# A decoder layer on eight cores: convolution groups moved out of the GLU blocks, beside four edits of queues and engines

## The chip, the cores and the metric

The kernel runs on all 8 cores of one Trainium2 chip (two dies of four cores). No core waits for another. The metric is the device time in microseconds of the slowest core. A core's engines are TensorE (PE in the profile; PEld is its weight load), VectorE (DVE), ScalarE (ACT), GpSimd (POOL) and SyncE (SP). GpSimd and SyncE do little but issue DMAs, each in its own order.

## The reference, cut to what matters

One step of a decoder layer for a prompt of 8192 tokens and for 128 short samples. Each core has ten tiles of 128 tokens: one that overlaps the core before it, eight of its own, and one of samples. What bears on the change is the front of the layer:

```python
mod = jnp.dot(jax.nn.silu(c), w_ada) + b_ada
sh1, sc1, g1, sh2, sc2, g2 = jnp.split(mod[:, None, :], 6, axis=-1)
u = layer_norm(x) * (1 + sc1) + sh1
proj = jnp.dot(u, w_in)
q, k, v, glu_a, glu_b, gate_a, gate_b = jnp.split(proj, SPLITS, axis=-1)
...
glu = glu_a * jax.nn.sigmoid(glu_b)
conv_in = jnp.concatenate([conv_prev, glu], axis=1)
conv = jax.nn.silu(layer_norm(causal_depthwise(conv_in, w_dw, b_dw), cn_gain, cn_bias))
merged = jax.nn.sigmoid(gate_a) * jnp.dot(attn, w_br_attn) + jax.nn.sigmoid(gate_b) * jnp.dot(conv, w_br_conv)
```

Attention, the merge, two layer norms and a SwiGLU feed-forward follow. The GLU outputs of the last positions are returned too (`cnew`).

## The kernel before

All instructions stand in an order written out by hand, one program for each engine, with semaphores between them.

**Load and turn.** SP loads ten tiles of x (`xs`, 1 MB each, two buffers), with four small constant loads behind the second. For each tile VectorE takes statistics (`stat`), ScalarE writes the normalized tile (`z0`), TensorE turns it, and both copy it to `uT`. Between the tiles TensorE computes the adaLN columns (`ada_cols`, line 656) from weights in `ring`, four slots that GpSimd fills; a slot is filled again when TensorE has released it. VectorE then multiplies `uT` by the scale.

**GLU blocks.** There are eight units `i8` of 256 columns (value and gate), each in three chunks of tokens. Units 0, 1, 2, 4 and 6 (`UNSHIFTED`) are multiplied before the adaLN shift is known; their raw sums go to `rawG`, and a correction `corr` is added later (`fix`, lines 1339 and 1341). Units 3, 5 and 7 are multiplied after the shift; these are the three GLU blocks that stand in TensorE's order from 217 us. For every unit in turn ScalarE takes the sigmoid (`sgt`, line 1126) and VectorE multiplies (`glu`, lines 1390 to 1405): the bf16 product goes to `glS` and the last chunk in f32 to `gf`, which has two buffers. SP writes `glS` to `gluD` in DRAM, waits until it has landed, reads it back in another layout into `XP` (four reads, 512 rows of 592 B), and then writes `gf` to `cnew`. VectorE may write `gf` of unit i only when `cnew` of unit i - 2 has landed. TensorE's results lie in eight banks, taken in turn; a bank is free when its reader has read it.

**Convolution groups.** The causal convolution is 32 groups of 32 channels. For group g VectorE builds a block matrix (`block`, line 1411, 128x1152) into one of three `blk` buffers, TensorE does 18 small matmuls (lines 761 and 762), ScalarE copies to `Y` and squares, VectorE adds both to running sums (`sums`, lines 1420 and 1421). `blk` of group g + 3 can be built once group g's matmuls are done. The table `CONV_AT` says behind which chunk the groups stand. At places of k and q VectorE does the rotary products (`rope`) of chunk c first, and then the sums and builds of the groups behind chunk c - 1.

**v, k, first q.** TensorE then multiplies v (ten tiles), k and the first quarter of q (three chunks each), with groups between, and the attention follows. GpSimd's order of loads has one wait that matters here: ahead of v's weights it waits for `gf` of unit 6 and then loads the second part of the convolution state into `XP` (line 472).

Of the kernel before, what the change touches and what calls it, by code (L numbers as in the profile page):

```python
# [6 lines left out]
F32 = mybir.dt.float32  # L7
# [5 lines left out]
D = 2048  # L13
# [33 lines left out]
def glu_order():  # L47
# [7 lines left out]
NG = 32  # L55
CONV_AT = {("glu", 5, 1): (0,), ("glu", 5, 2): (1, 2), ("glu", 7, 0): (3, 4), ("glu", 7, 1): (5, 6), ("glu", 7, 2): (7, 8),
           ("v", 1): (9, 10), ("v", 3): (11, 12), ("v", 5): (13, 14), ("v", 7): (15, 16), ("v", 9): (17, 18),
           ("k", 0): (19, 20), ("k", 1): (21, 22, 23), ("k", 2): (24, 25), ("q", 0): (26, 27), ("q", 1): (28, 29), ("q", 2): (30, 31)}
EARLY = {("glu", 3): (2, 0), ("glu", 5): (2, 1), ("glu", 7): (2, 2), ("v",): (2, 3), ("k",): (2, 4), ("q", 0): (2, 5)}
# [153 lines left out]
def emit(nc, at, bank, final):  # L213
# [51 lines left out]
    with ExitStack() as st:  # L265
# [18 lines left out]
        cb_out, cv_in = [landed(f"cb{i}_out") for i in range(3)], landed("cv_in")  # L284
        xs_in = [landed(f"xs{i}_in") for i in range(2)]
        row_out = landed("row_out")
# [27 lines left out]
        def small(name, shape, dt=F32):  # L314
# [58 lines left out]
        raw = [place(f"raw{i}", [128, 2, 1152], F32, RAW + 9216 * i) for i in range(2)]  # L373
        xs = [place(f"xs{i}", [128, D], F32, YO + 8192 * i) for i in range(2)]
        sgt = [place(f"sgt{i}", [128, 416], F32, QO + 1664 * i) for i in range(2)]
        home = {0: place("home0", [128, 4096], BF16, QO + 6656), 1: place("home1", [128, 4096], BF16, YO + 16384), 2: place("home2", [128, 4096], BF16, YO),
                4: place("home4", [128, 4096], BF16, YO + 8192), 6: place("home6", [128, 4096], BF16, GLU + 9472)}
# [121 lines left out]
        def sp_program(e):  # L499
# [3 lines left out]
            for t in range(10):  # L503
                if t >= 2:
                    sp.wait_ge(act_done, ("z", t - 2))
                    sp.wait_ge(xs_in[t % 2], t - 2)
                xs_in[t % 2].up(e.dma_start(out=xs[t % 2][:], in_=xin[t]), t)
                if t == 1:
                    const_in.up(e.dma_start(out=flg[:], in_=flagd))
                    const_in.up(e.dma_start(out=onesq[:], in_=onesd))  # L510
                    const_in.up(e.dma_start(out=cvT[:], in_=cvd.rearrange("p (i w) -> p i w", w=3)))
                    const_in.up(e.dma_start(out=sink[:], in_=sinkd.rearrange("p (i w) -> p i w", w=4)), "all")
            rope_in.up(e.dma_start(out=identf[:], in_=identd))

            for i8 in range(8):
                sp.wait_ge(dve_done, ("gf", i8))
                glu_out[i8 % 4].up(e.dma_start(out=gluD[i8], in_=glS[i8 % 4][:]), i8)
                if i8 >= 2:
                    sp.wait_ge(xp_in[i8 % 2], i8 - 2)
                sp.wait_ge(glu_out[i8 % 4], i8)  # L520
                if i8 == 2:
                    sp.wait_ge(pe_done, ("cor", 6))
                if i8 == 5:
                    sp.wait_ge(dve_done, ("gf", 6))
                for q in range(4):
                    xp_in[i8 % 2].up(e.dma_start(out=XP[32 * q:32 * q + 32, 4 * i8:4 * i8 + 4, 128:424],
                                                 in_=gluD[i8, :, q, :].rearrange("(h c) n -> c h n", h=4)), i8)
                gf_out[i8 % 2].up(e.dma_start(out=cnew[i8], in_=gf[i8 % 2][:, 128:384]), i8)
                if i8 == 2:
                    rope_in.up(e.dma_start(out=rcos[:], in_=ropec))  # L530
                    rope_in.up(e.dma_start(out=rsin[:], in_=ropes), "all")
# [528 lines left out]
        def act_program(e):  # L1060
# [9 lines left out]
            def z0(t):  # L1070
                act.wait_ge(dve_done, ("aggr", t))
                act.go(e.activation(out=rstd0[:, t % 2:t % 2 + 1], in_=mv[:, 1:2], func=AF.Sqrt, bias=eps_t[:, 0:1], scale=1.0), ("root", t))
                act.wait_ge(dve_done, ("nmr", t))
                if t >= 2:
                    act.wait_ge(pe_done, ("T0", t - 2))
                act.go(e.activation(out=zt0[t % 2][:], in_=xs[t % 2][:], func=AF.Identity, bias=nmr0[:, t % 2:t % 2 + 1], scale=rstd0[:, t % 2:t % 2 + 1]), ("z", t))

# [33 lines left out]
            for kind, *a in glu_order():  # L1111
                i8, c = a
                lo, hi = GCH[c]
                k = GIDX[(i8, c)]
                u = ("glu", i8, c, 1)
                if i8 in UNSHIFTED:
                    u = ("done", i8, c, 1)
                    act.wait_ge(dve_done, ("fix", i8))
                    p = rawG[i8][:, 1, lo - 96:hi - 96]
                else:  # L1120
                    p = psum(u)
                if k == 0:
# [153 lines left out]
        def dve_program(e):  # L1276
# [23 lines left out]
            def stat(t):  # L1300
                dve.wait_ge(xs_in[t % 2], t)
                dve.fence()
                for c in range(4):
                    dve.go(e.bn_stats(out=stats[:, c, :], in_=xs[t % 2][:, c * 512:(c + 1) * 512]))
                dve.step(e.bn_aggr(out=mv[:], in_=stats[:]), ("aggr", t))
# [26 lines left out]
            def fix(i):  # L1332

                dve.wait_ge(act_done, ("rawG", i))
                dve.fence()
                j = UNSHIFTED.index(i)
                for w in range(2):
                    x = rawG[i][:, w, 0:1056]
                    dve.go(e.tensor_scalar(out=x, in0=x, scalar1=corr[:, j, w, 0:1], scalar2=None, op0=ALU.add))
                    v = rawG[i][:, w, 1056:1184].rearrange("p (t s) -> p t s", s=16)  # L1340
                    dve.go(e.tensor_tensor(out=v, in0=v, in1=corr[:, j, w, 1:17].unsqueeze(1).to_broadcast([128, 8, 16]), op=ALU.add), ("fix", i))
                dve.fence()

# [24 lines left out]
            for j, i in enumerate(UNSHIFTED):  # L1368
                p = psum(("cor", i))
                dve.go(e.tensor_copy(out=corr[:, j, :, :], in_=p[:, 0:64].rearrange("p (w c) -> p w c", w=2)[:, :, 0:17]), ("free", ("cor", i)))  # L1370
            shift(1)
            shift(2)
# [50 lines left out]
            def convs(*at):  # L1423
                for g in CONV_AT.get(at, ()):
                    sums(g)
                    if g + 3 < NG:
                        block(g + 3)

            def early(*key):
# [452 lines left out]
```

## Time and profile before

| | us |
|---|---|
| median of 3 runs (lowest, highest) | 2201.2 (2197.42, 2202.11) |
| the profiled execution | 2201.12 |
| its span on the slowest core (core 3) | 2199.6 |
| spans of the eight cores | 2189.8 to 2199.6 |
| TensorE busy | 1978.6 (90%) |
| VectorE busy | 809.4 (37%) |
| ScalarE busy | 450.5 (20%) |

The profile is one execution. Its page gives busy times; further views give the stretches of the span, the instructions of an engine in order of time with what ended the idle time ahead of each, the chain of work that ended last, and the DMA queues. "q1 hardware_dynamic" is SP's queue, "q0 software_dynamic" GpSimd's, which also turns f32 into bf16.

### The profile page before, as it was taken

The page shows a single profiled execution, that of the slowest core. Times are in us where ns is not written, and L with a number is a line of the kernel's source. Part 1 is how long each engine was busy: PE and PEld are TensorE (multiplying, and loading weights), DVE is VectorE, ACT ScalarE, POOL GpSimd, SP SyncE. Part 2 cuts the span into 40 slices and gives each one's busy share as a digit, 9 for nine tenths or more (in the row PEclk, how much of TensorE's full clock was granted, in tenths as well). Part 3 has the DMA queues.
Part 4 walks back from the last instruction along what each step waited for, and adds up shares of the span by engine and source line. Part 5 has one row for each costly group of instructions (what it writes and reads, how often), then busy time and mean ns, then how long its engine had stood idle before and what let it go on. Part 6 is the DMA issues. An engine that isn't in the chain of part 4 may idle for free.

```text
span 2199.6 us, 34175 instructions; the slowest of 8 cores (2189.8 to 2199.6 us)
## 1 busy us (share of the span) xinstructions
PE 1978.6 (90%) x14132; PEld 1156.9 (53%) x14132; DVE 809.4 (37%) x1542; ACT 450.5 (20%) x819; POOL 94.8 (4%) x174
## 2 busy tenths in 40 slices
PE   1279688778879999999999999999999999999997
PEld 1146366555556666664445666544666654566643
DVE  2440556667752212226871111233111123311178
ACT  2221122345553111112561000000000000000012
POOL 1000100000000000000000000000000000000000
PEclk9999789899999999999999999999999999999998
DMA  9978773457645465477354797333384323444432
GB/s 189 215 119 141 132 135 72 77 101 123 105 89 135 107 100 112 79 135 208 135 153 79 161 189 169 77 77 68 69 153 83 72 47 69 90 84 74 86 110 115
DMA packets 50840, 249.26 MB, mean 113 GB/s; under 512 B 10136, under 2 KB 19864, under 8 KB 23072
## 3 DMA queue, kind: packets, MB, share of 16 engines
q0 software_dynamic: 28320, 171.97, 44.5%
q1 hardware_dynamic: 22368, 75.12, 10.9%
q8 instruction: 114, 1.87, 0.3%
q14 instruction: 38, 0.31, 0.1%
HBM read 393.51 MB, written 30.88 MB: 193 GB/s over the span
## 4 chain that ended last, share of the span: by engine, by line
PE 75%; DVE 11%; DMA 7%; issue 3%; ACT 3%; SPq 0%; DVEq 0%; POOL 0%; ACTq 0%; POOLq 0%
PE quad L646 58%; PE quad L738 5%; PE quad L988 3%; PE quad L888 3%; DMA xs<-xin 3%; PE quad L761 1%; DVE tW L1610 1%; DMA ring<-wo 1%; PE quad L656 1%; DVE sx L1489 1%; DVE XR L1732 1%; ACT mergedT L1244 1%; DMA ring<-wa 1%; DMA cnew<-gf 1%; DVE tmp L1723 1%
## 5 line engine op out<-in xcount | busy, mean ns | idle before, releaser
L646 PE MATMUL quad<-mergedT,ring 128*128 128x384 bf16 x4224 | 692.4, 327 | 7.0 <-ACT mergedT L1244 6.0
L646 PEld LDWEIGHTS quad<-mergedT,ring 128*128 128x128 bf16 x4224 | 413.4, 98 | 282.7 <-issue 12.3
L646 PE MATMUL quad<-ring,hT 128*128 128x512 bf16 x1152 | 249.0, 379 | 0.0
L646 PE MATMUL quad<-uT,ring 128*128 128x384 bf16 x1344 | 220.4, 326 | 0.0
L646 PEld LDWEIGHTS quad<-ring,hT 128*128 128x128 bf16 x1152 | 112.7, 98 | 135.7
L646 PEld LDWEIGHTS quad<-uT,ring 128*128 128x128 bf16 x1344 | 131.4, 98 | 86.9
L1689 DVE TENSOR_TENSOR hT<-quad,tA 128x384 bf16<-128x384 f32 x66 | 36.8, 558 | 307.0 <-PE quad L646 300.3
L1689 DVE TENSOR_TENSOR hT<-quad,tB 128x384 bf16<-128x384 f32 x66 | 36.8, 557 | 299.3 <-PE quad L646 299.3
L1269 ACT ACTIVATE tA<-quad 128x384 f32<-128x384 f32 x66 | 32.5, 492 | 557.5 <-PE quad L646 557.5
L656 PE MATMUL quad<-csT,ring 128*128 128x17 bf16 x1536 | 46.7, 172 | 70.8 <-ACT uT L1081 46.9
L738 PE MATMUL quad<-uT,ring 128*128 128x384 bf16 (+2 forms) x480 | 92.4, 355 | 13.3 <-DVE glS L1394 7.2
L888 PE MATMUL quad<-uT,ring 128*128 128x384 bf16 x480 | 90.0, 339 | 7.9 <-DVE mod L1292 3.1
L1269 ACT ACTIVATE tB<-quad 128x384 f32<-128x384 f32 x66 | 32.5, 492 | 304.6 <-PE quad L646 304.6
L1203 ACT ACTIVATE sg<-quad 128x384 bf16<-128x384 f32 x84 | 40.5, 494 | 260.9 <-PE quad L646 260.9
L1714 DVE TENSOR_TENSOR tW<-quad,g2p 128x512 f32<-128x512 f32 x64 | 44.2, 691 | 132.1 <-PE quad L646 132.1
L449 POOL DMA_DIRECT2D ring<-w x71 | 37.6, 530 | 1144.4 <-PE quad L646 882.3
L988 PE MATMUL quad<-woR,mergedT 128*128 128x512 bf16 x360 | 80.6, 379 | 4.7 <-DVE tW L1659 1.9
L656 PEld LDWEIGHTS quad<-csT,ring 128*128 128x128 bf16 x1536 | 44.9, 98 | 76.0 <-issue 72.9
L738 PEld LDWEIGHTS quad<-uT,ring 128*128 128x128 bf16 x480 | 48.7, 104 | 52.8 <-issue 24.1
L1292 DVE TENSOR_TENSOR mod<-quad,bT 128x34 f32<-128x34 f32 x48 | 9.4, 195 | 175.1 <-PE quad L656 174.6
L761 PE MATMUL quad<-XP,blk 128*128 128x256 bf16 x288 | 47.8, 291 | 27.1 <-DVE blk L1411 27.1
L646 PE MATMUL quad<-convT,ring 128*128 128x384 bf16 x384 | 70.3, 326 | 0.0
(219 smaller groups left out, 2092.2 us busy)
## 6 DMA issues: line engine op xcount, KB each, us to landing
ring<-w POOLq DMA_DIRECT2D x71, 1024.0 KB, 8.8
ring<-wa POOLq DMA_DIRECT2D x48, 1024.0 KB, 16.2
ring<-wgt POOLq DMA_DIRECT2D x16, 1024.0 KB, 11.9
xs<-xin SPq DMA_DIRECT2D x10, 1024.0 KB, 14.5
XS<-xin SPq DMA_DIRECT2D x9, 1024.0 KB, 5.5
x1D<-XS SPq DMA_DIRECT2D x9, 1024.0 KB, 3.9
XR<-x1D SPq DMA_DIRECT2D x9, 1024.0 KB, 5.7
ring<-wbr POOLq DMA_DIRECT2D x8, 1024.0 KB, 8.3
```

The source lines that it names most:

```text
L449: ring_in[n % NRING].up(e.dma_start(out=ring[n % NRING][:], in_=src), n)
L646: ins = e.matmul(out, lhsT=lhsT, rhs=rhs, start=(i == 0), stop=(i == len(pairs) - 1))
L656: ins = e.matmul(p[:, jj * 32:jj * 32 + 17], lhsT=r[:, kc, jj * 128:(jj + 1) * 128], rhs=csT[:, kc, :], start=(kc == 0), stop=(kc == 15))
L738: ins = e.matmul(p[:, 0:hi - lo], lhsT=rv[:, kc, w * 128:(w + 1) * 128], rhs=uT[:, kc, lo:hi], start=(kc == 0), stop=(kc == 15))
L761: e.matmul(p[:, 0:256], lhsT=lhsT, rhs=XP[:, g, 160 + m:416 + m], start=(m == 0), stop=(m == 8), skip_group_check=True)
L888: ins = e.matmul(p[:, 0:384], lhsT=r[:, kc, w * 128:(w + 1) * 128], rhs=uT[:, kc, lo:hi], start=(kc == 0), stop=(kc == 15))
L988: ins = e.matmul(ps[b0 + n % 2], lhsT=mergedT[:, t, kc, :], rhs=r[:, (kc % 8) * 512:(kc % 8 + 1) * 512], start=(kc == 0), stop=(kc == 15))
L1203: act.go(e.activation(out=sg[j % 3][:, w, c * 384:(c + 1) * 384], in_=p[:, 0:384], func=AF.Sigmoid), ("free", u))
L1244: act.go(e.activation(out=mergedT[:, t, kc, :], in_=pv[:, k8, :], func=AF.Identity, bias=mod2[:, 0, kc, 0:1], scale=mod2[:, 1, kc, 0:1]), ...
L1269: act.go(e.activation(out=(tA if k % 2 == 0 else tB)[:], in_=p[:, 0:384], func=AF.Silu), ("free", u))
L1689: dve.go(e.tensor_tensor(out=hT[:, jj, c * 384:(c + 1) * 384], in0=p[:, 0:384], in1=(tA if k % 2 == 0 else tB)[:], op=ALU.mult), ("free", u))
L1714: dve.step(e.tensor_tensor(out=tW[:], in0=p[:], in1=(g2s if t == 8 else g2p)[:, cs], op=ALU.mult), ("free", u))
```

## The change

1. x has four buffers instead of two, and a load waits for the tile four back. The weights `home1` move to another place to make room.
2. In SP's order `cnew` of a unit stands right behind `gluD`, and the `XP` reads of a unit stand behind the writes of the next unit.
3. The 1056-wide adds of `fix` go from VectorE to ScalarE; VectorE keeps the two 128-wide ones.
4. The build of group g + 3 stands ahead of the sums of group g.
5. `CONV_AT` is new. Behind GLU blocks 5 and 7 stood nine groups, in v ten, in k seven, in the first q block six. Now four stand in block 7, ten in v, nine in k and nine in q.

```diff
-CONV_AT = {("glu", 5, 1): (0,), ("glu", 5, 2): (1, 2), ("glu", 7, 0): (3, 4), ("glu", 7, 1): (5, 6), ("glu", 7, 2): (7, 8),
-           ("v", 1): (9, 10), ("v", 3): (11, 12), ("v", 5): (13, 14), ("v", 7): (15, 16), ("v", 9): (17, 18),
-           ("k", 0): (19, 20), ("k", 1): (21, 22, 23), ("k", 2): (24, 25), ("q", 0): (26, 27), ("q", 1): (28, 29), ("q", 2): (30, 31)}
+CONV_AT = {("glu", 7, 0): (0,), ("glu", 7, 1): (1,), ("glu", 7, 2): (2, 3),
+           ("v", 1): (4, 5), ("v", 3): (6, 7), ("v", 5): (8, 9), ("v", 7): (10, 11), ("v", 9): (12, 13),
+           ("k", 0): (14, 15, 16), ("k", 1): (17, 18, 19), ("k", 2): (20, 21, 22), ("q", 0): (23, 24, 25), ("q", 1): (26, 27, 28), ("q", 2): (29, 30, 31)}
...
-        xs = [place(f"xs{i}", [128, D], F32, YO + 8192 * i) for i in range(2)]
+        xs = [place(f"xs{i}", [128, D], F32, YO + 8192 * i) for i in range(4)]
...
-                if t >= 2:
-                    sp.wait_ge(act_done, ("z", t - 2))
-                    sp.wait_ge(xs_in[t % 2], t - 2)
-                xs_in[t % 2].up(e.dma_start(out=xs[t % 2][:], in_=xin[t]), t)
+                if t >= 4:
+                    sp.wait_ge(act_done, ("z", t - 4))
+                    sp.wait_ge(xs_in[t % 4], t - 4)
+                xs_in[t % 4].up(e.dma_start(out=xs[t % 4][:], in_=xin[t]), t)
...
-            for i8 in range(8):
-                sp.wait_ge(dve_done, ("gf", i8))
-                glu_out[i8 % 4].up(e.dma_start(out=gluD[i8], in_=glS[i8 % 4][:]), i8)
-                if i8 >= 2:
-                    sp.wait_ge(xp_in[i8 % 2], i8 - 2)
-                sp.wait_ge(glu_out[i8 % 4], i8)
-                if i8 == 2:
+            for i8 in range(9):
+                if i8 < 8:
+                    sp.wait_ge(dve_done, ("gf", i8))
+                    glu_out[i8 % 4].up(e.dma_start(out=gluD[i8], in_=glS[i8 % 4][:]), i8)
+                    gf_out[i8 % 2].up(e.dma_start(out=cnew[i8], in_=gf[i8 % 2][:, 128:384]), i8)
+                if i8 == 0:
                     sp.wait_ge(pe_done, ("cor", 6))
-                if i8 == 5:
-                    sp.wait_ge(dve_done, ("gf", 6))
+                    continue
+                k = i8 - 1
+                if k >= 2:
+                    sp.wait_ge(xp_in[k % 2], k - 2)
+                sp.wait_ge(glu_out[k % 4], k)
...
-                gf_out[i8 % 2].up(e.dma_start(out=cnew[i8], in_=gf[i8 % 2][:, 128:384]), i8)
-                if i8 == 2:
+                if i8 == 3:
...
+                    if c == 0:
+                        act.wait_ge(dve_done, ("corr", i8))
+                        for w in (1, 0):
+                            x = rawG[i8][:, w, 0:1056]
+                            act.go(e.activation(out=x, in_=x, func=AF.Identity, bias=corr[:, UNSHIFTED.index(i8), w, 0:1], scale=1.0), ("fix", i8))
+                        act.fence()
...
-                    x = rawG[i][:, w, 0:1056]
-                    dve.go(e.tensor_scalar(out=x, in0=x, scalar1=corr[:, j, w, 0:1], scalar2=None, op0=ALU.add))
...
-                dve.fence()
+                dve.wait_ge(act_done, ("fix", i))
...
                 for g in CONV_AT.get(at, ()):
-                    sums(g)
                     if g + 3 < NG:
                         block(g + 3)
+                    sums(g)
```

Three places show it in the engines' own order. The first is SP's queue at the first GLU units; `gluD`, `cnew` and `XP` are the tensors named above. Before:

```order
L517 DMA gluD<-glS_76 128x1184
L526 DMA XP<-gluD 32x4x296 x4
L528 DMA cnew<-gf_125 128x256
L517 DMA gluD<-glS_77 128x1184
L526 DMA XP<-gluD 32x4x296 x4
L528 DMA cnew<-gf_126 128x256
L517 DMA gluD<-glS_78 128x1184
```

Now, in SP's queue at the same place:

```order
L518 DMA gluD<-glS_76 128x1184
L519 DMA cnew<-gf_127 128x256
L518 DMA gluD<-glS_77 128x1184
L519 DMA cnew<-gf_128 128x256
L528 DMA XP<-gluD 32x4x296 x4
L518 DMA gluD<-glS_78 128x1184
L519 DMA cnew<-gf_127 128x256
```

The write of `cnew` has moved ahead of the reads, and the reads of a unit behind the writes of the next.

The second is ScalarE at the first two units; `sgt` are the sigmoids. Before:

```order
L1109 ACTIVATE rawG_122<-quad 128x384 x4
L1126 ACTIVATE sgt_111<-rawG_118 128x416
L1126 ACTIVATE sgt_112<-rawG_118 128x384
L1126 ACTIVATE sgt_111<-rawG_118 128x384
L1126 ACTIVATE sgt_112<-rawG_119 128x416
L1126 ACTIVATE sgt_111<-rawG_119 128x384
```

Now, on ScalarE at the same place:

```order
L1110 ACTIVATE rawG_124<-quad 128x384 x4
L1123 ACTIVATE rawG_120<-rawG_120,corr 128x1056 x2
L1133 ACTIVATE sgt_113<-rawG_120 128x416
L1133 ACTIVATE sgt_114<-rawG_120 128x384
L1133 ACTIVATE sgt_113<-rawG_120 128x384
L1123 ACTIVATE rawG_121<-rawG_121,corr 128x1056 x2
L1133 ACTIVATE sgt_114<-rawG_121 128x416
```

Two adds now stand ahead of the three sigmoids of each unit that was multiplied early.

The third is VectorE at the second chunk of k; `rt` and `kT` are the rotary products. Before:

```order
L1463 TENSOR_TENSOR kT<-rt_127,rt_129 128x384
L1464 TENSOR_TENSOR kT<-rt_130,rt_128 128x384
L1420 TENSOR_TENSOR ysum<-ysum,Y 128x288
L1421 TENSOR_TENSOR ysq<-ysq,sq_101 128x288
L1411 TENSOR_TENSOR blk_88<-ids,wt 128x1152
L1420 TENSOR_TENSOR ysum<-ysum,Y 128x288
L1421 TENSOR_TENSOR ysq<-ysq,sq_100 128x288
L1411 TENSOR_TENSOR blk_89<-ids,wt 128x1152
```

Now, on VectorE at the same place:

```order
L1469 TENSOR_TENSOR kT<-rt_129,rt_131 128x384
L1470 TENSOR_TENSOR kT<-rt_132,rt_130 128x384
L1417 TENSOR_TENSOR blk_89<-ids,wt 128x1152
L1426 TENSOR_TENSOR ysum<-ysum,Y 128x288
L1427 TENSOR_TENSOR ysq<-ysq,sq_100 128x288
L1417 TENSOR_TENSOR blk_87<-ids,wt 128x1152
L1426 TENSOR_TENSOR ysum<-ysum,Y 128x288
L1427 TENSOR_TENSOR ysq<-ysq,sq_101 128x288
L1417 TENSOR_TENSOR blk_88<-ids,wt 128x1152
```

There are three builds behind the rotary products instead of two, and each stands ahead of the sums beside it.

## Rows read from the trace of the kernel before

**Rows 1.** Two stretches: us, busy of each engine (count), TensorE clock, DMA share, GB/s

```profile
217.00:319.00 102.00, 76.57 (x705) 47.82 (x706) 61.02 (x168) 21.03 (x43) 8.82 (x8) 0.83 0.70 129
...
350.60:421.60 71.00, 55.36 (x463) 36.03 (x460) 46.16 (x79) 12.27 (x27) 2.69 (x6) 0.90 0.33 66
```

**Rows 2.** TensorE's waits, 100 to 430 us: who, us in total, times, longest

```profile
PE quad L761 <- DVE blk L1411: 27.1, 7, 5.7
...
PE quad L738 <- DVE glS L1394: 7.2, 1, 7.2
PE quad L738 <- ACT sgt L1126: 5.2, 1, 5.2
```

**Rows 3.** Chain that ended last, in order of time: start, us, what

```profile
239.24 0.77 DVE rawG L1339
...
244.40 0.77 DVE rawG L1339
...
246.13 13.93 DMA gluD<-glS
```

**Rows 4.** VectorE's waits, 232 to 320 us

```profile
DVE gf L1401 <- DMA cnew<-gf: 24.2, 4, 11.2
```

**Rows 5.** VectorE in order of time: start, us, instruction, idle before and releaser

```profile
57.04 2.47 DVE L1304 BATCH_NORM_STATS2 stats<-xs 128x6 f32<-128x512 f32 x4 [6.09 <-DMA xs<-xin]
...
99.23 2.47 DVE L1304 BATCH_NORM_STATS2 stats<-xs 128x6 f32<-128x512 f32 x4 [6.52 <-DMA xs<-xin]
...
265.19 0.56 DVE L1401 TENSOR_TENSOR gf<-quad,sgt 128x384 f32<-128x384 f32 x1 [3.69 <-DMA cnew<-gf]
```

**Rows 6.** TensorE in order of time, 119 to 389 us

```profile
119.45 1.00 PE L656 MATMUL quad<-csT,ring 128*128 128x17 bf16 x32 [6.89 <-ACT uT L1081]
...
319.04 4.79 PE L646 MATMUL quad<-ring,uT 128*128 128x256 bf16 x32
...
365.10 0.27 PE L761 MATMUL quad<-XP,blk 128*128 128x256 bf16 x1
...
369.73 0.37 PE L761 MATMUL quad<-XP,blk 128*128 128x256 bf16 x1 [3.26 <-DVE blk L1411]
...
373.41 0.81 PE L738 MATMUL quad<-uT,ring 128*128 128x384 bf16 x4
...
383.90 0.37 PE L761 MATMUL quad<-XP,blk 128*128 128x256 bf16 x1 [5.13 <-DVE blk L1411]
...
388.22 1.00 PE L656 MATMUL quad<-csT,ring 128*128 128x17 bf16 x32
```

**Rows 7.** DMA queues, 25 to 30 us: packets, MB, share of 16 engines

```profile
q0 software_dynamic: 110, 0.77, 96.2%
q1 hardware_dynamic: 110, 0.03, 4.1%
```

**Rows 8.** DMA queues, 35 to 105 us

```profile
q0 software_dynamic: 1121, 8.16, 68.0%
q1 hardware_dynamic: 985, 7.10, 32.9%
```

**Rows 9.** DMA queues, 252 to 256 us

```profile
q0 software_dynamic: 87, 0.70, 92.7%
q1 hardware_dynamic: 85, 0.04, 8.2%
```

**Rows 10.** ScalarE's rows on tile zt: shortest, median, longest ns, first and last start

```profile
L1076 ACT ACTIVATE zt<-xs,nmr,rstd x10: 2093/2094/2096, 15.9 to 125.7; 128x2048 bf16<-128x2048 f32 x10
```

**Rows 11.** Groups by line, 217 to 319 us: busy us, mean ns, idle before

```profile
L1411 DVE TENSOR_TENSOR blk<-ids,wt 128x1152 bf16<-128x1152 bf16 x11 | 14.7, 1355 | 0.0
...
L1420 DVE TENSOR_TENSOR ysum<-ysum,Y 128x288 f32<-128x288 f32 x7 | 3.2, 458 | 0.2
```

**Rows 12.** GpSimd in order of time, the state load ahead of v's weights

```profile
296.88 1.02 POOL L472 DMA_DIRECT2D XP<-stTd x1 [54.81 <-DVE glS L1390]
```

**Rows 13.** DMA issues, 298.0 to 298.6 us, v's weights: KB, us to landing

```profile
ring<-w POOLq DMA_DIRECT2D x1, 1024.0 KB, 15.2
```

More of the change, by code:

```diff
@@ L284, in emit @@
         cb_out, cv_in = [landed(f"cb{i}_out") for i in range(3)], landed("cv_in")
-        xs_in = [landed(f"xs{i}_in") for i in range(2)]
+        xs_in = [landed(f"xs{i}_in") for i in range(4)]
         row_out = landed("row_out")
@@ L373, in emit @@
         raw = [place(f"raw{i}", [128, 2, 1152], F32, RAW + 9216 * i) for i in range(2)]
-        xs = [place(f"xs{i}", [128, D], F32, YO + 8192 * i) for i in range(2)]
+        xs = [place(f"xs{i}", [128, D], F32, YO + 8192 * i) for i in range(4)]
         sgt = [place(f"sgt{i}", [128, 416], F32, QO + 1664 * i) for i in range(2)]
-        home = {0: place("home0", [128, 4096], BF16, QO + 6656), 1: place("home1", [128, 4096], BF16, YO + 16384), 2: place("home2", [128, 4096], BF16, YO),
+        home = {0: place("home0", [128, 4096], BF16, QO + 6656), 1: place("home1", [128, 4096], BF16, GLU), 2: place("home2", [128, 4096], BF16, YO),
                 4: place("home4", [128, 4096], BF16, YO + 8192), 6: place("home6", [128, 4096], BF16, GLU + 9472)}
@@ L513, in sp_program @@
             rope_in.up(e.dma_start(out=identf[:], in_=identd))
-            for i8 in range(8):
-                sp.wait_ge(dve_done, ("gf", i8))
-                glu_out[i8 % 4].up(e.dma_start(out=gluD[i8], in_=glS[i8 % 4][:]), i8)
-                if i8 >= 2:
-                    sp.wait_ge(xp_in[i8 % 2], i8 - 2)
-                sp.wait_ge(glu_out[i8 % 4], i8)
-                if i8 == 2:
-                    sp.wait_ge(pe_done, ("cor", 6))
-                if i8 == 5:
-                    sp.wait_ge(dve_done, ("gf", 6))
+            for i8 in range(9):
[4 more added lines that the diff above has]
+                if i8 == 0:
+                    sp.wait_ge(pe_done, ("cor", 6))
+                    continue
[3 more added lines that the diff above has]
+                sp.wait_ge(glu_out[k % 4], k)
                 for q in range(4):
-                    xp_in[i8 % 2].up(e.dma_start(out=XP[32 * q:32 * q + 32, 4 * i8:4 * i8 + 4, 128:424],
-                                                 in_=gluD[i8, :, q, :].rearrange("(h c) n -> c h n", h=4)), i8)
-                gf_out[i8 % 2].up(e.dma_start(out=cnew[i8], in_=gf[i8 % 2][:, 128:384]), i8)
-                if i8 == 2:
+                    xp_in[k % 2].up(e.dma_start(out=XP[32 * q:32 * q + 32, 4 * k:4 * k + 4, 128:424],
+                                                in_=gluD[k, :, q, :].rearrange("(h c) n -> c h n", h=4)), k)
+                if i8 == 3:
                     rope_in.up(e.dma_start(out=rcos[:], in_=ropec))
@@ L1075, in z0 @@
                     act.wait_ge(pe_done, ("T0", t - 2))
-                act.go(e.activation(out=zt0[t % 2][:], in_=xs[t % 2][:], func=AF.Identity, bias=nmr0[:, t % 2:t % 2 + 1], scale=rstd0[:, t % 2:t % 2 + 1]), ("z", t))
+                act.go(e.activation(out=zt0[t % 2][:], in_=xs[t % 4][:], func=AF.Identity, bias=nmr0[:, t % 2:t % 2 + 1], scale=rstd0[:, t % 2:t % 2 + 1]), ("z", t))
             def turned0(t):
@@ L1300, in stat @@
             def stat(t):
-                dve.wait_ge(xs_in[t % 2], t)
+                dve.wait_ge(xs_in[t % 4], t)
                 dve.fence()
                 for c in range(4):
-                    dve.go(e.bn_stats(out=stats[:, c, :], in_=xs[t % 2][:, c * 512:(c + 1) * 512]))
+                    dve.go(e.bn_stats(out=stats[:, c, :], in_=xs[t % 4][:, c * 512:(c + 1) * 512]))
                 dve.step(e.bn_aggr(out=mv[:], in_=stats[:]), ("aggr", t))
@@ L1370, in dve_program @@
                 dve.go(e.tensor_copy(out=corr[:, j, :, :], in_=p[:, 0:64].rearrange("p (w c) -> p w c", w=2)[:, :, 0:17]), ("free", ("cor", i)))
+                dve_done.note(("corr", i))
             shift(1)
```

## Prediction

> **What bounds the kernel now.** I read the stretches first. TensorE is the bound from 647 us on, and nothing in that part is edited, so it should only shift. Two stretches are different: from 217 to 319 us (the GLU block) TensorE is busy 76.57 of 102 us at a mean granted clock of 0.83, and from 350.6 to 421.6 us (k and the first q block) 55.36 of 71 us at 0.90 [rows 1]. TensorE's waits say for whom: 27.1 us for `blk` tiles of VectorE, 7.2 and 5.2 us for the GLU products and sigmoids that free its banks [rows 2]. The chain of waits says what is behind these: the `rawG` adds of one unit begin 5.16 us after those of the unit before (239.24, 244.40), and then the write of `gluD` takes 13.93 us [rows 3]. VectorE stands still 24.2 us in four waits, the longest 11.2 (unit 2), because `gf` may not be overwritten before `cnew` has landed [rows 4]. A third bound is at the start: VectorE waits 6.52 us for tile 7 of x, which lands at 99.1 us [rows 5]; the work behind it (z, turn, scalings, the statistics of tile 8) follows without a gap of its own, and TensorE's dense work begins only at 119.45, released by the copy at its end [rows 6].
>
> **Four x buffers: -8 us.** Before 35 us the third load cannot profit: it stands in SP's queue behind the small constant loads. From 25 to 30 us that queue moved 110 packets of 0.03 MB while GpSimd's moved 110 of 0.77 MB [rows 7]: one packet each in turn, so a small one costs as much time as a weight packet beside it. Tile 3 still lands at 56.9 [rows 5]. Later SP's queue sometimes runs dry: from 35 to 105 us it moved 985 packets against 1121 [rows 8]. From the shares of that row a GpSimd packet takes 0.680 x 70 x 16 / 1121 = 0.68 and an SP packet 0.37 engine-us; strictly in turn 128 pairs (one tile) take 1.05 x 128 / 16 = 8.4 us. Tiles 4 to 7 would then land 4 x 8.4 = 33.6 us after 56.9, at 90.5 instead of 99.1. The whole chain up to 119.45 hangs on tile 7 and shifts with it, about 8 us. The weights lose some 40 packets (2.6 us) by then; the column at 119.45 waits for a copy and not for its weights [rows 6], so these have slack. Without it the term would be 2.6 us less. Bounds: 0 (the engines are full already, the order alone changes) and 11.
>
> **Wide adds from VectorE to ScalarE.** Ten adds of 0.77 us [rows 3] leave VectorE (7.7 us). On ScalarE I price one by the 2048-wide row of 2.094 us [rows 10]: 1056 / 2048 of it is 1.08, with a fixed part some 1.14 us. They need no VectorE result but `corr`, so the first pair hides in ScalarE's idle time; for the others ScalarE now sets the pace of a unit: 2 x 1.14 + 3 sigmoids of about 0.5 + hand-overs of 0.5, about 4.3 us instead of 5.16. Unit 2 is then done at 246.5, and TensorE's wait of 5.2 us for a bank [rows 2] shrinks to some 2.
>
> The Trainium skill (ScalarE: Activation LUTs, Rules for kernel authors) speaks against this: plain adds belong on VectorE, which is faster per element. The rows agree on the price (0.77 against some 1.14), but the adds run beside VectorE's products; kept where they are, the pace would stay at 5.16 and the forecast some 3 us longer.
>
> **`cnew` ahead of `XP` in SP's queue.** Unit 0's write now lands before unit 2 needs `gf`: the wait of 11.2 goes. What is late next is the write of unit 1, issued at about 242.5, just as two weight loads of 128 packets each start. In turn again (from 252 to 256 us 87 against 85 packets [rows 9]) its 256 packets, `gluD` and `cnew`, last as long as the loads, to about 258. So unit 3 writes `gf` at 258, not at 265.19 [rows 5]. Unit 4 waits for unit 2's write behind 512 `XP` packets, until about 262; then come three `blk` builds of 1.355 us [rows 11] and units 5 and 6, whose `gf` is done at about 274 instead of 296.9, when GpSimd's wait for it ends [rows 12]. The `XP` reads are a unit later, but no convolution needs them before the seventh block.
>
> **Groups placed later, in the GLU block.** Five of nine groups leave it, and the `blk` waits between. TensorE's own work from 217 is its busy 76.57 us [rows 1] less five groups (6.5) and less what the low clock added: at a mean of 0.83 a third of the stretch ran at 1.2 GHz, and as 25 of those 35 us were idle, I take back 8. That leaves 62 us, with some 5 us of waits, so it reaches v at 284. But v's weights are issued by GpSimd behind its wait for `gf` of unit 6, which now ends 274, and behind the state load, whose issue takes 1.02 us [rows 12]; in the trace v's load landed 15.2 us after its own issue [rows 13]. They land at about 290.5, and v begins there instead of 319.04 [rows 6]: -28.5. Without cover the idle 6 us cost the low clock at v's start as well, as they do now (the first 32 matmuls take 4.79 us). Bounds: -36 (weights no wait) and -15 (each `gf` still waits for its write as now). v has ten groups as before and is covered.
>
> **Groups placed later, in k and q: +10 us.** Five more groups go there. In the first k and q chunks the `blk` tiles are built ahead: one more group each, 1.3 us (365.10 to 369.73 less 3.26 idle [rows 6]). In the other four places all three `blk` are built after the rotary products, since VectorE runs `rope` of chunk c before the builds of chunk c-1. Then TensorE waits 2.1 (rest of `rope`) + 1.355 = 3.5, and each group takes VectorE a build and two sums, 1.355 + 2 x 0.4 (0.458 less the overlap) = 2.15 us [rows 11], the same as a group at the low clock (383.90 to 388.22 for two [rows 6]). A place costs 3.5 + 3 x 2.15 = 9.9, or 9.0 where the last group is back at the high clock. Now the first of them, with three groups, takes 8.3 (365.10 to 373.41), the second, with none built ahead, 5.13 + 4.32 = 9.45 [rows 6], and the two of q, one built ahead and one behind, 1.3 + 3.26 + 2.15 = 6.7 each; the second will have 0.75 more, for the copies of the new keys. Middle differences: 1.2, 0.8, 2.7 and 2.7, together 7.4; with the two first chunks 10. Bounds 8.7 and 12.2. That a build now precedes the sums saves 0.8 in each first wait and is in these 3.5 us; at places of two groups in v nothing waits.
>
> **Sum.** -8 - 28.5 + 10 = -26.5. The profiled execution took 2201.1 us (span 2199.6), the median of the runs is 2201.2, so the same sum stands for both: 2174.6, say 2175 us. Its own range, with half of the spread of each term, is 2167 to 2182.
>
> **Rivals.**
> Loads no earlier: from 35 us the DMA engines are full (shares 68.0 and 32.9% [rows 8]), and more loads in flight may only reorder. Against it is the deficit of 136 packets. The first term goes: 2183. Chance 0.17. The Trainium skill (DMA: Bandwidth & Descriptors, Issuing engines are not separate DMA queues) says that the loads of all issuing engines run on the same 16 engines and interleave, so a deeper queue on one of them would add no bandwidth; by that alone this rival is the case. The trace agrees on the sharing (110 against 110 packets); whose turn is left empty is what it adds.
> The write-backs stay the gate: if `cnew` lands later than 258 or the next ones again wait behind `XP` and the rotary tables, v begins at 304, -15: 2188. For it: the 13.93 us of `gluD`. Chance 0.13.
> Weights no gate: v's load takes half of its 15.2 us, or `gf` of unit 6 comes earlier; v begins when TensorE gets there, at 284, -35: 2168. Chance 0.16.
> Slower: the waits in k and q keep the clock low. At a mean of 0.90 a fifth of these 71 us now runs at 1.2 GHz [rows 1]; with a wait of 3.5 us in each of four places it could stay there. All of TensorE's 55.36 busy us at half speed would be some 45 us more, and the sum +18: 2220. It decides from 60% of that stretch's work at 1.2 GHz on. Against it: after the wait of 3.26 us at 369.73 TensorE was up to speed again by the next chunk, 3.7 us on (373.41, four matmuls in 0.81 [rows 6]). Chance 0.03.
>
> **Chances and range.** Forecast 0.51, the rivals as given. All but the last and a part of the second (0.02 that it lands within 0.2%, which is about what a measurement can tell from no change) are faster: 0.95 faster, 0.02 same, 0.03 slower. The range takes in the forecast's own, the first three rivals' times but for the tail of the second, and reaches 2161 below, where the third meets the upper bound of the first term: 2161 to 2189.
>
> **What would show it.** Right: the dense TensorE work begins at 111 (not 119); the `gf` wait of unit 2 is gone and unit 3's is there, ended by `cnew`; TensorE's idle time ahead of v is ended by a weight DMA; v begins near 282 in the new clock; from there to the first scores about 112 us instead of 102.6, with four waits of 3 to 4 us for `blk`; after that the same 1778 us. Wrong: dense work still at 119, or v later than 295, or k and q as long as before.

## The result and the profile after

The changed kernel takes 2182.74 us (median) against 2201.65 in the same comparison: ratio **0.9918, 95% interval 0.9896 to 0.9941**, 13 to 23 us faster. One of the four executions of each kernel took 9 to 12% longer (in the changed kernel the cores of one die then show a granted clock of 0.89 to 0.90 instead of 0.98); it counts in the medians and not in the ratio. The forecast of 2175 had the sign and the range (2161 to 2189) right, but a third of the 26.5 us that it promised did not come: 18 came.

The stretches that answer to [rows 1], and the whole way from v to the first scores, on the slowest core (core 3 again):

```profile
210.30:287.10 76.80, 63.95 (x616) 40.18 (x616) 47.31 (x147) 27.46 (x43) 9.33 (x9) 0.89 0.85 159
319.10:399.00 79.90, 62.95 (x554) 41.93 (x551) 55.33 (x94) 17.06 (x37) 2.73 (x6) 0.89 0.35 59
287.10:399.00 111.90, 94.92 (x920) 70.19 (x921) 74.19 (x119) 30.49 (x68) 2.78 (x6) 0.91 0.42 77
```

The GLU block has shrunk from 102 to 76.8 us, k and the first q block have grown from 71 to 79.9. TensorE's waits from 100 to 430 us, against [rows 2]:

```profile
PE quad L762 <- DVE blk L1417: 16.1, 6, 4.3
...
PE quad L647 <- DMA ring<-w: 8.6, 1, 8.6
...
PE quad L739 <- ACT sgt L1133: 2.3, 1, 2.3
```

Of the waits for banks, 7.2 and 5.2 us, 2.3 us are left; a new one, for v's weights, has come. Where they lie shows in TensorE's order, against [rows 6]:

```profile
113.16 1.00 PE L657 MATMUL quad<-csT,ring 128*128 128x17 bf16 x32 [6.89 <-ACT uT L1082]
...
287.14 5.11 PE L647 MATMUL quad<-ring,uT 128*128 128x256 bf16 x31 [8.63 <-DMA ring<-w]
...
338.61 0.37 PE L762 MATMUL quad<-XP,blk 128*128 128x256 bf16 x1 [3.61 <-DVE blk L1417]
...
353.72 0.37 PE L762 MATMUL quad<-XP,blk 128*128 128x256 bf16 x1 [4.28 <-DVE blk L1417]
...
378.12 0.27 PE L762 MATMUL quad<-XP,blk 128*128 128x256 bf16 x1 [3.61 <-DVE blk L1417]
...
392.64 0.27 PE L762 MATMUL quad<-XP,blk 128*128 128x256 bf16 x1 [3.61 <-DVE blk L1417]
```

Dense work begins at 113.16 instead of 119.45; TensorE reaches v at 278.5 and waits 8.63 us; four places in k and q wait for a block. VectorE, against [rows 4] and the `gf` row of [rows 5], now waits for one `cnew` alone (unit 3), and unit 6's `gf` is written at 267.03:

```profile
252.45 0.56 DVE L1407 TENSOR_TENSOR gf<-quad,sgt 128x384 f32<-128x384 f32 x1 [12.03 <-DMA cnew<-gf]
...
267.03 0.56 DVE L1407 TENSOR_TENSOR gf<-rawG,sgt 128x384 f32<-128x384 f32 x1 [0.22 <-ACT sgt L1133]
```

GpSimd then issues the state load and, behind it, v's weights ([rows 12, 13]); they took 17.3 us to land (the last row: KB, us to landing):

```profile
268.60 1.02 POOL L472 DMA_DIRECT2D XP<-stTd x1 [33.89 <-DVE glS L1396]
269.62 0.55 POOL L449 DMA_DIRECT2D ring<-w x1
...
ring<-w POOLq DMA_DIRECT2D x1, 1024.0 KB, 17.3
```

**All eight cores.** One core's trace overstates the gain. From the trace of every core I took the first matmul of the corrections, of v and of the scores (the attention's first products). Means of eight cores, us, one profiled execution each; the last column is the ratio of the times to the kernel before in the same comparison, with its interval. The lower rows belong to the experiments further on:

| kernel | corrections | to v | v to scores | first scores | scores to end | ratio |
|---|---|---|---|---|---|---|
| before | 216.6 | 98.1 | 101.7 | 416.4 | 1778.4 | 1 |
| after | 210.8 | 74.0 | 112.9 | 397.7 | 1778.0 | 0.9918 (0.9896 to 0.9941) |
| a1_old_places | 212.6 | 87.0 | 98.1 | 397.7 | 1778.5 | 0.9905 (0.988 to 0.993) |
| a2_two_x | 216.8 | 76.2 | 113.4 | 406.4 | 1778.9 | 0.9938 (0.9923 to 0.9954) |
| a3_adds_dve | 212.7 | 77.0 | 113.1 | 402.8 | 1779.0 | 0.9935 (0.9919 to 0.9951) |
| a4_reads_first | 213.3 | 86.4 | 119.5 | 419.2 | 1779.5 | 1.0019 (1.0008 to 1.003) |
| c4_sums_first | 211.1 | 75.0 | 116.2 | 402.3 | 1778.0 | 0.9949 (0.9936 to 0.9962) |
| b1_places_alone | 213.8 | 86.0 | 120.5 | 420.4 | 1781.2 | 1.0056 (1.0035 to 1.0078) |
| c3_order_alone | 215.6 | 89.7 | 101.1 | 406.5 | 1777.5 | 0.9969 (0.9957 to 0.9981) |
| b2_v_first | 210.0 | 67.7 | 111.2 | 388.8 | 1777.8 | 0.9905 (0.987 to 0.9939) |
| b3_builds_first | 209.9 | 74.9 | 90.6 | 375.4 | 1780.0 | 0.9828 (0.9814 to 0.9842) |
| b4_v_and_builds | 210.3 | 66.9 | 88.5 | 365.6 | 1777.5 | 0.9800 (0.9787 to 0.9813) |
| c1_old_places_both | 211.2 | 86.0 | 81.5 | 378.7 | 1777.2 | 0.9848 (0.9834 to 0.9863) |
| c2_before_builds | 215.6 | 97.2 | 81.3 | 394.0 | 1778.0 | 0.9915 (0.9902 to 0.9929) |

The start gave 5.8 us, the way to v 24.1, v to the scores took back 11.2: 18.7 at the scores, and nothing after. The start wanders between executions: 209.9 to 213.3 in the nine kernels with four x buffers, 213.8 to 216.8 in the five with two. The means of the two kinds are 4.4 us apart, so 5.8 is more than the four buffers bring on the average.

### The profile page after: what moved, and what is told of

Its sections match the earlier page's. It is cut to its first block, busy times and chain, and to the rows that moved or that the text cites. A ratio compares the mean times of both kernels' runs of the same rounds, so it can differ in the third digit from the quotient of the medians.

```text
span 2181.8 us, 34183 instructions; the slowest of 8 cores (2165.0 to 2181.8 us)
## 1 busy us (share of the span) xinstructions
PE 1974.2 (90%) x14132; PEld 1155.3 (53%) x14132; DVE 803.2 (37%) x1532; ACT 460.9 (21%) x829; POOL 94.8 (4%) x174
## 3 DMA queue, kind: packets, MB, share of 16 engines
q1 hardware_dynamic: 22368, 75.12, 11.2%
## 4 chain that ended last, share of the span: by engine, by line
PE 76%; DVE 11%; DMA 6%; issue 3%; ACT 3%; SPq 0%; DVEq 0%; ACTq 0%; POOL 0%; POOLq 0%
PE quad L647 59%; PE quad L739 4%; PE quad L989 4%; DMA xs<-xin 4%; PE quad L889 3%; DVE tW L1616 1%; PE quad L762 1%; DVE sx L1495 1%; PE quad L657 1%; DVE XR L1738 1%; ACT mergedT L1251 1%; DVE tmp L1729 1%; DMA ring<-w 1%; DMA cnew<-gf 1%; DMA dwR<-w 1%
## 5 line engine op out<-in xcount | busy, mean ns | idle before, releaser
L647 PEld LDWEIGHTS quad<-mergedT,ring 128*128 128x128 bf16 x4224 | 413.5, 98 | 282.7 <-issue 12.2
L739 PE MATMUL quad<-uT,ring 128*128 128x384 bf16 (+2 forms) x480 | 86.7, 341 | 3.6 <-ACT sgt L1133 2.3
L647 PE MATMUL quad<-qT,ring 128*128 128x384 bf16 x384 | 70.2, 326 | 0.0
```

What stands on the lines that cost most here:

```text
L647: ins = e.matmul(out, lhsT=lhsT, rhs=rhs, start=(i == 0), stop=(i == len(pairs) - 1))
L739: ins = e.matmul(p[:, 0:hi - lo], lhsT=rv[:, kc, w * 128:(w + 1) * 128], rhs=uT[:, kc, lo:hi], start=(kc == 0), stop=(kc == 15))
```

## The experiments

**One edit undone at a time.** Each kernel is the changed one with a single edit taken back.

a1_old_places, the groups:

```diff
-CONV_AT = {("glu", 7, 0): (0,), ("glu", 7, 1): (1,), ("glu", 7, 2): (2, 3),
+CONV_AT = {("glu", 5, 1): (0,), ("glu", 5, 2): (1, 2), ("glu", 7, 0): (3, 4), ("glu", 7, 1): (5, 6), ("glu", 7, 2): (7, 8),
...
```

> Four of the edits (four x buffers, wide adds on ScalarE, cnew ahead of the state reads, builds ahead of the sums), with the 32 groups at their old places (nine in the GLU block, ten in v, seven in k, six in q). My theory, that v starts when its weights have landed and that these leave when GpSimd has seen gf of unit 6: three builds and three pairs of sums (2.1 us each) now stand on VectorE ahead of gf of unit 6, so v starts about 6 us later than in the changed kernel (near 293 instead of 287), and k and q cost nothing extra, 101 to 103 us from v's start to the first scores instead of 112. Net 3 to 5 us faster than the changed kernel: ratio to the kernel before near 0.990, so that the move of the groups by itself is worth nothing or less. Rival, the move is what the change lives on: TensorE waits in units 5 and 7 for XP rows and blocks, v starts 12 us or more later, ratio 0.995 or above.

Measured 0.9905. The move, the edit that names the change, makes no measurable difference beside the other four: it takes 13.0 us from the way to v and gives 14.8 back behind it. Of the 13 the largest single piece is a wait for `XP` in unit 5 (TensorE, core 5 of this kernel):

```profile
261.55 0.37 PE L762 MATMUL quad<-XP,blk 128*128 128x256 bf16 x1 [9.56 <-DMA XP<-gluD]
```

Seven of this kernel's cores have that wait (6.1 to 11.6 us), and no core of the kernel before: at the old places SyncE's new order, which reads a unit later, comes too late for the first groups.

a2_two_x (home1 moves with it):

```diff
-        xs = [place(f"xs{i}", [128, D], F32, YO + 8192 * i) for i in range(4)]
+        xs = [place(f"xs{i}", [128, D], F32, YO + 8192 * i) for i in range(2)]
```

> The changed kernel with two x buffers again (home1 back at its old place); all else as changed. My theory, that the start only shifts everything behind it: the corrections 6 us later on the mean of the cores (216.6 instead of 210.9) and all of it kept, ratio 0.9918 + 0.0026 = 0.9944, 5 to 7 us slower than the changed kernel. Rival, the four buffers give back what they gain because v waits for its weights anyway: the weights are tied to gf of unit 6, which moves with the start, so this rival needs gf of unit 6 to stand where it was; then ratio 0.992 and a wait for v's weights near 3 us instead of 5 to 9.

Measured 0.9938, near the expected ratio; its interval overlaps that of the changed kernel, so the time alone does not tell the two apart. In the traces the corrections come 6.0 us later than in the changed kernel (3.5 to 4.2 later than in a1, a3 and a4, which ran in the same comparison), and nothing behind makes it up: the first scores come 8.7 us later.

a3_adds_dve:

```diff
-                        for w in (1, 0):
-                            x = rawG[i8][:, w, 0:1056]
-                            act.go(e.activation(out=x, in_=x, func=AF.Identity, bias=corr[:, UNSHIFTED.index(i8), w, 0:1], scale=1.0), ("fix", i8))
...
+                    dve.go(e.tensor_scalar(out=x, in0=x, scalar1=corr[:, j, w, 0:1], scalar2=None, op0=ALU.add))
```

> The changed kernel with the ten 1056-wide adds back on VectorE; all else as changed. My theory: VectorE's wait for cnew of unit 1 (12 us, ahead of gf of unit 3) swallows the adds of units 0 to 2, and those of units 4 and 6 (four of 1.14 us) come ahead of gf of unit 6, so v starts 4 to 5 us later than in the changed kernel; k and q unchanged: ratio about 0.994. Rival, ScalarE's adds (about 1.1 us each plus a fence) were as long on its path as they were on VectorE's: no difference, ratio 0.992.

The way to v is 3.0 us longer, as the forecast priced it (expected here: 4 to 5); the two ratios overlap, so only the trace shows it. From `gf` of unit 3 to `gf` of unit 6, where no write stands in the way, it takes 16.91 us on seven cores of this kernel (here core 0), and 14.57 to 14.59 on seven cores of the changed one (core 3 above: 252.45 to 267.03):

```profile
256.22 0.56 DVE L1402 TENSOR_TENSOR gf<-quad,sgt 128x384 f32<-128x384 f32 x1 [9.18 <-DMA cnew<-gf]
...
273.13 0.56 DVE L1402 TENSOR_TENSOR gf<-rawG,sgt 128x384 f32<-128x384 f32 x1 [0.22 <-ACT sgt L1127]
```

So 2.3 us of the 3.0 are the adds; the rest is within what the stretch varies. One add costs 1.16 us on ScalarE and 0.77 on VectorE. The Trainium skill (ScalarE: Activation LUTs, Rules for kernel authors) says that plain adds belong on VectorE. The two prices agree with that, but the rule is outweighed in this stretch, where ScalarE is busy 27 of 77 us and its adds run beside VectorE's products.

a4_reads_first:

```diff
             for i8 in range(8):
                 sp.wait_ge(dve_done, ("gf", i8))
                 glu_out[i8 % 4].up(e.dma_start(out=gluD[i8], in_=glS[i8 % 4][:]), i8)
...
                 gf_out[i8 % 2].up(e.dma_start(out=cnew[i8], in_=gf[i8 % 2][:, 128:384]), i8)
```

> The changed kernel with SyncE's old order (each unit's four state reads ahead of its cnew write); all else as changed. My theory: gf of unit 2 waits again for cnew of unit 0 until about 17 us behind the corrections plus the reads, VectorE's wait grows from 12 to about 24 us, gf of unit 6 and v's weights come 10 to 14 us later: ratio 0.997. Rival, the wait for cnew of unit 1 takes its place in either order: ratio 0.992 to 0.993.

Measured 1.0019, twice the loss expected: the way to v loses the 12 us, and 6.6 more go behind it, which neither theory had. They go on cores 4 to 7 alone (117.7 to 130.3 us from v to the scores; cores 0 to 3 keep 112.3 to 114.9). On core 6 (its first scores are the latest; lines of that kernel) the chain of waits and TensorE's order say why:

```profile
287.10 30.34 DMA cnew<-gf
...
318.55 1.28 DVE blk L1416
```

```profile
298.16 5.85 PE L646 MATMUL quad<-ring,uT 128*128 128x256 bf16 x32 [8.23 <-DMA ring<-w]
...
319.97 0.37 PE L761 MATMUL quad<-XP,blk 128*128 128x256 bf16 x1 [15.96 <-DVE blk L1416]
```

Behind the reads, `cnew` of unit 5 meets v's weights; unit 7's `gf` waits for it, and the builds for v's places stand behind that `gf` in VectorE's order, so TensorE waits 15.96 us inside v.

c4_sums_first (edit 4 of the list):

```diff
-                    if g + 3 < NG:
-                        block(g + 3)
                     sums(g)
+                    if g + 3 < NG:
+                        block(g + 3)
```

> The changed kernel with each place's sums ahead of its build again (the fifth edit undone). My theory: at the second and third places of k and q, where TensorE waits for a block, the first build comes 0.9 us later (two sums of 0.45 us), and so does that of the glu and v places only where TensorE waits, hardly anywhere: 3 to 5 us slower than the changed kernel, ratio 0.9935. Rival: the sums fill VectorE's wait for the group three back, no difference, ratio 0.992.

v to scores is 3.3 us longer, the time about 0.3% (the intervals just overlap). The two sums ahead of the first build show where TensorE waits for it: on core 3 the four waits are 4.46, 5.14, 4.47 and 4.47 us, against 3.61, 4.28, 3.61 and 3.61 above.

**One edit alone, in the kernel before.** b1_places_alone is the new `CONV_AT`; c3_order_alone is SyncE's new order:

```diff
+                    gf_out[i8 % 2].up(e.dma_start(out=cnew[i8], in_=gf[i8 % 2][:, 128:384]), i8)
...
+                k = i8 - 1
```

> The kernel before with nothing changed but the places of the groups (four in the last GLU unit, ten in v, nine in k, nine in the first q block). From the run with the old places and the four other edits, on the mean of eight cores, the move took 13 us from the stretch between the corrections and v (87.0 to 74.0) and gave 15 us back between v and the first scores (98.1 to 112.9). My theory, that the move only carries work from one side of v's start to the other: ratio between 0.998 and 1.003. Rival, the move gains by itself since builds and sums leave VectorE ahead of gf of unit 6: ratio 0.995 or below.

> The kernel before with nothing changed but SyncE's order (cnew right behind gluD, the state reads one unit later). Undoing it in the changed kernel cost 1.0%. My theory, that it is the main part of the change: VectorE's waits for cnew in front of gf (24 us) fall to about 12, gf of unit 6 and v's weights come 10 to 13 us earlier: ratio near 0.995. Rival, it only matters at the new places, where v's weights meet the last units' cnew writes: ratio 0.998 to 1.000.

The move alone makes the kernel **slower**, by 0.35 to 0.78%; I had expected no difference. The way to v is shortened all the same (98.1 to 86.0), but v to scores grows by 18.8 us, not 11 to 15. Of that 14.5 are what c4 has too (116.2 against 101.7: the new places with the sums ahead of the builds), and cores 0, 1, 5 and 7 show no more (115.7 to 117.0). The rest comes from cores 2, 3, 4 and 6 (122.0 to 130.3) by the chain that a4 showed: VectorE waits for a late `cnew`, and TensorE then 4.9 to 12.2 us for a block inside v. VectorE on core 3:

```profile
307.87 0.56 DVE L1401 TENSOR_TENSOR gf<-quad,sgt 128x384 f32<-128x384 f32 x1 [20.91 <-DMA cnew<-gf]
```

The order alone brings 8.4 us on the way to v and 0.31%, a little less than expected. At the old places three of its cores wait 6.7 to 8.4 us for `XP` in unit 5, which the kernel before does not. At the new places it is worth 1.0%: the two edits belong together.

**The two waits that the change leaves.** b2_v_first moves GpSimd's wait and state load behind v's load, b3_builds_first swaps two statements on VectorE (q likewise), b4_v_and_builds does both:

```diff
-                if key == ("ada", 2, 2):
+                if key == ("v",):
                     pool.wait_ge(dve_done, ("gf", 6))
```

```diff
-                rope("k", None, c, lo, hi, kT[:, 0, lo:hi], kT[:, 1, lo:hi], c == 2)
                 if c > 0:
                     convs("k", c - 1)
+                rope("k", None, c, lo, hi, kT[:, 0, lo:hi], kT[:, 1, lo:hi], c == 2)
```

> The changed kernel with GpSimd's wait for gf of unit 6 and the second part of the state load placed behind the issue of v's weights instead of ahead of it; no other edit. My theory, weights as the gate: the wait for them in front of v (4.6 to 8.7 us by core, 6.8 on the mean) goes, v starts when TensorE has done unit 7, the state's second part is wanted only at k's third place and is in time: 6 to 7 us faster than the changed kernel, ratio near 0.989. Rival: v's megabyte now flies beside the gluD and cnew writes of units 5 to 7, VectorE waits longer for cnew in front of gf, builds come late and TensorE waits at v's places instead: ratio 0.992 or more.

> The changed kernel with VectorE's builds and sums of each place in k and q put ahead of the rope of the chunk that follows, not behind it; no other edit. My theory: TensorE's waits for a block at k's and q's second and third places (3.6 and 4.3 us at k's) are the rope that stands ahead of the builds; with 3 builds and sums (6.5 us) under a chunk's 5.2 us of products and rope behind them, a place takes about 10 us on both engines instead of 14: the stretch from v to the first scores falls from 113 to 99 to 102 us, ratio 0.986. Rival, VectorE as a whole is the bound (its sums wait for ScalarE's squares, its builds for the group three back): the wait only changes its name, 113 to 108, ratio 0.990.

> Both of the two edits before: v's weights issued ahead of the wait for gf of unit 6, and builds ahead of rope in k and q. My theory, two separate waits: the gains add, 6 to 7 us and 11 to 14 us, ratio 0.982 to 0.984. Rival, the blocks for v's and k's places come from VectorE at a pace that gf of unit 7 sets, so an earlier v only waits at its places: no better than builds first alone.

b2: the weights leave at 255.54 on core 3 and TensorE no longer waits for them; v starts 7.2 us earlier on the mean, the scores 8.9. The ratio's interval is too wide to tell it from the changed kernel; but v starts earlier on each of the eight cores, by 2.4 to 11.5 us (281 to 287 us after, 274 to 281 here).

```profile
255.54 0.53 POOL L449 DMA_DIRECT2D ring<-w x1 [19.43 <-PE quad L739]
273.62 1.02 POOL L472 DMA_DIRECT2D XP<-stTd x1 [17.56 <-PE quad L739]
```

b3 gave 22 us, more than the 11 to 14 expected. From v to the scores on core 3:

```profile
288.40:378.40 90.00, 87.50 (x920) 67.40 (x921) 72.89 (x117) 30.42 (x67) 3.18 (x6) 0.98 0.55 98
```

Against the last row of the first fence the stretch is 21.9 us shorter: TensorE's idle time falls from 17.0 to 2.5, and its busy time from 94.92 to 87.50 for the same matmuls, as the granted clock rises from 0.91 to 0.98. I had priced the waits only; the clock that came back with them is a third of the gain. The waits were the order on VectorE, not its load: VectorE's busy time is the same (74.19 and 72.89), and TensorE no longer waits for a block.

b4 beats both kernels: **0.9800 (0.9787 to 0.9813)**, 2154.56 us against 2197.97 in its comparison. On core 3:

```profile
210.30:278.60 68.30, 64.26 (x615) 40.20 (x616) 41.83 (x138) 26.92 (x42) 5.58 (x8) 0.93 0.82 162
278.60:367.20 88.60, 86.17 (x929) 66.73 (x926) 78.40 (x126) 30.86 (x68) 3.71 (x7) 1.00 0.69 112
```

In both stretches TensorE is busy over 94% of the time.

**What the move is worth then.** c1_old_places_both is b4 with the old `CONV_AT` (as in a1), c2_before_builds the kernel before with b3's swap.

> The version with v's weights ahead and builds ahead of rope, with the groups at their old places (nine in the GLU block, ten in v, seven in k, six in q). It asks what the move is worth once k and q no longer wait for blocks. My theory: the waits of the old places in the GLU block stay (9.6 us for XP rows in unit 5, builds ahead of gf), 87 us from the corrections to v; v to the first scores falls to 80 to 84 us; first scores near 380 instead of 366, ratio near 0.986, so the move is now worth 10 to 15 us. Rival: TensorE is the bound wherever the groups stand, ratio 0.980 as with the new places.

> The kernel before with nothing changed but VectorE's builds and sums ahead of rope in k and q. My theory, that rope ahead of the builds was the cost of k and q before the change too: the stretch from v to the first scores falls from 102 to 82 to 86 us, nothing else moves, ratio 0.991 to 0.993, as much as the whole change brings. Rival, with 7 and 6 groups the waits there are short and VectorE's own work takes their place: ratio 0.997 or more.

Both came as my theory had it (c2 a little better: 81.3 us from v to the scores, where 82 to 86 were expected). With the two waits gone, the move brings 13 us at the scores (378.7 to 365.6) and half a per cent (0.9848 to 0.9800): at the old places TensorE still waits 10.0 us for `XP` in the GLU block (core 5):

```profile
PE quad L762 <- DMA XP<-gluD: 10.0, 1, 10.0
```

And the swap of two statements alone, in the kernel before, is worth 0.71 to 0.98%: as much as the whole change.

So the same edit cost 0.56% alone, made no measurable difference beside the four others, and brought 0.5% after the two further edits.

## Why the prediction was right in sign and too large

**Four x buffers, predicted -8, measured -5.8 (core 3: -6.3 at 113.16).** The mechanism held, and its rival (loads no earlier) fell: in a2 the corrections stand at 216.8 again. The queues from 35 to 105 us, against [rows 8]:

```profile
q0 software_dynamic: 1083, 7.93, 64.4%
q1 hardware_dynamic: 1083, 7.87, 36.1%
```

As many packets of one queue as of the other, as assumed. 128 pairs would take 70 x 128 / 1083 = 8.3 us, but tiles 3 and 7 land at 55.6 and 92.9, 9.3 us apiece:

```profile
55.62 2.47 DVE L1311 BATCH_NORM_STATS2 stats<-xs 128x6 f32<-128x512 f32 x4 [5.92 <-DMA xs<-xin]
...
92.93 2.47 DVE L1311 BATCH_NORM_STATS2 stats<-xs 128x6 f32<-128x512 f32 x4 [5.53 <-DMA xs<-xin]
```

The step that failed is "strictly in turn 128 pairs (one tile)", and with it "tiles 4 to 7 would then land 4 x 8.4 = 33.6 us after 56.9". Between these two landings SP's queue moved 581 packets for four tiles, 145 a tile:

```profile
DMA packets 1163, 8.49 MB, mean 227 GB/s; under 512 B 128, under 2 KB 128, under 8 KB 128
...
q1 hardware_dynamic: 581, 4.24, 36.7%
```

128 of the 1163 packets of all queues are under 512 B, 16 for each of the eight megabytes moved. A tile is thus 144 packets, the small ones have their turns too, and 70 x 144 / 1083 = 9.3 us is what was measured. That the term still came to 6.3 on core 3 is in part luck: "tile 3 still lands at 56.9" failed too, as it landed 1.4 us earlier than before (55.62 against 57.04); tiles 4 to 7 brought 4.9. The Trainium skill (DMA: Bandwidth & Descriptors, Issuing engines are not separate DMA queues) says that the loads of all engines share the 16 DMA engines; the rows agree, as the 0.77 MB that x gained came in part from the weights (8.16 to 7.93 MB), but the deeper queue did bring the x tiles forward.

**GLU block, predicted -28.5, measured -24.1 (core 3: -25.2).** The steps up to the weights came within 1.5 us of their times. Shifted by the measured 6.7 us at the corrections, unit 3's `gf` was due at 251 (252.45), unit 6's at 267 (267.03), TensorE at v at 277 (278.5), and v's weights were the gate, as forecast. Mis-sized is "in the trace v's load landed 15.2 us after its own issue": it took 17.3, and the issue came 1.0 us later than I had it. In its stretch the DMA engines are now busy 0.85 of the time instead of 0.70, which may be why; that was not tried apart. b2 shows the gate: with the load ahead of the wait, it is gone.

**k and q, predicted +10, measured +11.2 (core 3: +9.3).** Four waits of 3.6 to 4.3 us, of the kind and at the places named (3.5 each). That `rope` ahead of the builds is the cause, b3 shows. The 7.4 us of clock that b3 gave back do not belong to this term, as they were paid before the change too. From v to the first scores on core 3, the kernel before and then c2, which has the swap alone:

```profile
319.04:421.60 102.56, 86.92 (x836) 64.00 (x833) 66.94 (x109) 26.14 (x59) 3.30 (x7) 0.92 0.38 78
309.30:390.20 80.90, 80.20 (x837) 61.26 (x833) 66.54 (x109) 26.12 (x59) 3.27 (x7) 1.00 0.55 101
```

The same matmuls take 86.92 us at 0.92 and 80.20 at 1.00.

**After the scores, predicted the same 1778 us.** On the mean of the cores it is: 1777 to 1780 for all kernels but one (b1: 1781). On core 3 it is not: there the scores are 22.6 us earlier and the end 17.8. Of these 4.8 us, 3.0 lie in the last load and the products behind it. The chain on core 3 of the kernel before, then of after:

```profile
2081.13 13.34 DMA dwR<-w
2094.60 8.38 PE quad L1050 x38
```

```profile
2060.65 14.62 DMA dwR<-w
2075.41 10.06 PE quad L1051 x38
```

The same 38 matmuls, at a granted clock of 1.00 (2.4 GHz) and of 0.83 (a part at 1.2). Cores 0, 3, 5 and 7 before, and core 2 after, had the 8.38; the others 9.86 to 10.06. It differs from core to core in both kernels, and the mean of the stretch from the scores to the end does not move. A wait in core 3's attention stage that no engine is seen to end (4.0 us before, 6.9 after) is more than the rest; what sets it, and what takes the difference back, stays open.

**The sum.** On core 3 the scores come 22.6 us earlier (-6.7 - 25.2 + 9.3), 3.9 short of the forecast, and the end 17.8. The step that failed beside these sizes is "the same sum stands for both", the profiled execution and the median: core 3 before reached the scores at 421.6, 5.2 us behind the mean of the eight cores, and part of what its trace showed to gain was its own lateness. The means add up (-5.8 - 24.1 + 11.2 = -18.7) and agree with the time; against the forecast the three terms miss by 2.2, 4.4 and 1.2 us, all the same way, together 7.8. Of the rivals, "the write-backs stay the gate" is what happens without SyncE's new order (a4, b1), and "weights no gate" is b2.

## What to carry to other kernels

Price a move by what its new place lacks: here the move paid only when the write-backs left early, v's weights were issued ahead of the wait, and the builds stood ahead of the work that is not urgent (whether it needs both of the last two was not tried). Before moving work to another stage, read the in-order queue of the engine that feeds it: two statements swapped on VectorE brought as much as five edits. Read the gain of an edit on all cores, since the slowest core of one execution carries its own chance.

## What the runs showed of the hardware

A load of 1 MB counted as 144 packets, 16 of them under 512 B; with both queues at work from 35 to 105 us, 1083 packets of one passed beside 1083 of the other. A write of 128 KB took 30.34 us (a4, core 6) while GpSimd's queue moved 4.29 MB beside it, against a median of 4.4 us for three such writes issued from 255 to 270 us in the changed kernel. Closing four waits of about 4 us in 112 raised TensorE's granted clock from 0.91 to 0.98, and so returned half as much again as the waits themselves (7.4 beside 14.5 us of idle time; b3, core 3). The level of the clock in the tail's last 38 matmuls (8.38 or 10.06 us) differs from core to core in the same program.
